# Products of the backward shift addition: from GpSimd to ScalarE

## The edit

ScalarE makes the eight products, each as an activation with a scale for each partition, spread among its other work of the stage KEYS. GpSimd keeps the eight additions and their order. The two buffers and the semaphores stay; product c waits for addition c-2 as before.

```diff
@@ ScalarE
-            for j in range(2):
-                take("k", j, k_own[:, 2 * j:2 * j + 2, :], ACT.Copy)
-                if j == 0:
-                    split_gk(SLOTS + 1)
-                split_chunk(j + 2)
-                if j == 0:
-                    own_soft_plus(0)
+            def spread_shift(c):
+
+                act.wait_ge(m_bwd_added, CS * SLOTS)
+                if c > 2:
+                    act.wait_ge(m_full[1], c - 2)
+                act.activation(shift_part[c % 2][:, :], m_sum[1][:, 0, :], ACT.Copy, scale=h_shift[:, c - 1:c]).then_inc(shift_spread, 1)
+
+            spread_shift(1)
+            spread_shift(2)
+            take("k", 0, k_own[:, 0:2, :], ACT.Copy)
+            split_gk(SLOTS + 1)
+            spread_shift(3)
+            split_chunk(2)
+            spread_shift(4)
+            spread_shift(5)
+            own_soft_plus(0)
+            spread_shift(6)
+            take("k", 1, k_own[:, 2:4, :], ACT.Copy)
+            spread_shift(7)
+            split_chunk(3)
+            spread_shift(8)
@@ GpSimd
-            pool.wait_ge(m_bwd_added, CS * SLOTS)
             for c in range(1, CS):
-                if c > 2:
-                    pool.wait_ge(m_full[1], c - 2)
-                pool.tensor_tensor(shift_part[c % 2][:, :], m_sum[1][:, 0, :], h_shift[:, c - 1:c].broadcast_to([P, DK]),
-                                   ALU.mult).then_inc(shift_spread, 1)
                 pool.wait_ge(shift_spread, c)
                 pool.tensor_tensor(m_sum[1][:, c, :], m_sum[1][:, c, :], shift_part[c % 2][:, :], ALU.add).then_inc(m_full[1], 1)
```

## What the kernel has to compute

```python
h = rms_norm(x, g_pre) * (1.0 + scale) + shift          # scale, shift, gate from silu(c) @ w_ada
p_in, p_gate, q, k, v, gla_gate, lr_f, lr_b, bg_pool, bg_gla = split(h @ w_in)
y_pool = ((multiscale_pool(p_in) @ pool_w) * pool_scale * silu(p_gate)) @ w_proj_pool
la_f, la_b = (log_sigmoid(lr @ gk_up + gk_bias) / 16 for both directions)
o_f = gla_chunked(q, k, v, la_f, include_diag=True)     # gated linear attention, 4 heads
o_b = flip(gla_chunked(flip(q), flip(k), flip(v), flip(la_b), False))
y_gla = (rms_norm(o_f + o_b, gla_norm_g) * silu(gla_gate)) @ w_proj_gla
out = (sigmoid(bg_pool) * y_pool + sigmoid(bg_gla) * y_gla) @ w_out
x = x + gate * rms_norm(out, g_post)
```

## Where the time went without the edit

| | |
|---|---|
| median of 2 runs | 639.31 us (633.15 and 645.47) |
| profiled execution | 636.91 us, span of its slowest core (core 2) 635.3 us |
| spans of the 8 cores | 622.3 to 635.3 us |
| busy: TensorE, VectorE, ScalarE, GpSimd | 560.9, 420.9, 314.8, 270.4 us |
| 304 to 345 us, core 2: the same four | 31.21, 35.50, 18.01, 32.11 us of 41 |
| GpSimd additions L1702, core 2 | 8 of 1279/1558/3141 ns (least, median, most), first start 307.1, last start 336.3 us and 1.28 us long |
| ScalarE, 128x512 slices: L973, L1048 at 304.56 us | 0.685 us mean, 0.60 us |
| ScalarE L1080 waiting for L1702 | 11.5 us, once |

### Its profile

One profiled execution on the slowest core, in us unless ns is written; L12 is line 12 of the kernel. 1 busy time (PEld: TensorE's weight loads), 2 busy tenths in 40 slices (PEclk: granted clock), 3 DMA queues, 4 the chain that ended last, 5 costly groups with the idle time before them and its releaser, 6 DMA issues.

```text
span 635.3 us, 10541 instructions; the slowest of 8 cores (622.3 to 635.3 us)
## 1 busy us (share of the span) xinstructions
PE 560.9 (88%) x3516; PEld 498.7 (78%) x3516; DVE 420.9 (66%) x526; ACT 314.8 (50%) x444; POOL 270.4 (43%) x174
## 2 busy tenths in 40 slices
PE   3769979999999999977678989998999898969993
PEld 0346768888888888756678989998999897969993
DVE  1465668888878888687996883645455766444662
ACT  2225746767676766544526452254566442422432
POOL 1005315556565665544993570792000655461000
PEclk9787979999999999988797989998999899989997
DMA  7994243544443433403235223453443666684611
GB/s 241 333 326 145 67 136 115 143 130 127 118 138 119 140 106 100 137 2 84 84 115 162 72 68 116 150 151 115 134 126 119 183 237 217 208 299 138 199 68 66
DMA packets 19540, 91.02 MB, mean 143 GB/s; under 512 B 3216, under 2 KB 3216, under 8 KB 12704
## 3 DMA queue, kind: packets, MB, share of 16 engines
q1 hardware_dynamic: 18624, 85.12, 42.1%
q0 software_dynamic: 576, 4.19, 2.1%
q10 hardware_dynamic: 288, 1.05, 0.6%
HBM read 89.30 MB, written 1.05 MB: 142 GB/s over the span
## 4 chain that ended last, share of the span: by engine, by line
PE 65%; DVE 10%; DMA 7%; issue 6%; ACT 5%; POOL 5%; ACTq 1%; DVEq 0%; POOLq 0%; SPq 0%
PE ps L704 9%; PE ps L705 9%; PE ps L706 9%; PE ps L643 4%; DMA gk_in<-gk 4%; PE ps L590 4%; PE ps L592 4%; PE ps L591 4%; PE ps L645 4%; PE ps L644 4%; DVE w_lo L1305 3%; POOL shift_part L1699 3%; DMA stage<-chunks 2%; POOL m_sum L1702 2%; PE ps L580 2%
## 5 line engine op out<-in xcount | busy, mean ns | idle before, releaser
L1305 DVE TENSOR_TENSOR w_lo<-stage,w_hi 128x2048 fp32r<-128x2048 f32 x41 | 108.3, 2644 | 89.7 <-ACT w_hi L964 89.6
L964 ACT ACTIVATE w_hi<-stage 128x2048 fp32r<-128x2048 f32 x41 | 78.4, 1911 | 124.0 <-PE ps L706 102.3
L704 PE MATMUL ps<-h_own_hi,w_hi 128*128 128x256 f32 (+1 forms) x384 | 112.7, 294 | 11.2 <-DVE w_lo L1305 9.8
L1664 POOL TENSOR_TENSOR m_sum<-m_sum,m_part 128x512 f32<-128x512 f32 x63 | 85.5, 1373 | 65.5 <-ACT m_part L973 65.4
L705 PE MATMUL ps<-h_own_lo,w_hi 128*128 128x256 f32 (+1 forms) x384 | 111.5, 290 | 0.0
L706 PE MATMUL ps<-h_own_hi,w_lo 128*128 128x256 f32 (+1 forms) x384 | 111.1, 289 | 0.0
L704 PEld LDWEIGHTS ps<-h_own_hi,w_hi 128*128 128x128 f32 x384 | 75.6, 197 | 12.6 <-issue 12.5
L706 PEld LDWEIGHTS ps<-h_own_hi,w_lo 128*128 128x128 f32 x384 | 75.6, 197 | 0.0
L705 PEld LDWEIGHTS ps<-h_own_lo,w_hi 128*128 128x128 f32 x384 | 75.2, 196 | 0.1
L973 ACT ACTIVATE m_part<-ps,scale_bwd 128x512 f32<-128x512 f32 x56 | 38.0, 685 | 40.7 <-DVE m_sum L1318 32.4
L643 PE MATMUL ps<-kw_hi,xn_hi 128*128 128x512 f32 x112 | 45.8, 409 | 5.0 <-ACT m_part L973 3.9
(11 more groups left out here) (260 smaller groups left out, 1553.4 us busy)
## 6 DMA issues: line engine op xcount, KB each, us to landing
stage<-chunks SPq DMA_DIRECT2D x41, 1024.0 KB, 5.8
xs<-xr SPq DMA_DIRECT2D x17, 512.0 KB, 5.9
ada_w<-ada SPq DMA_DIRECT2D x8, 1024.0 KB, 13.9
xt<-xt SPq DMA_DIRECT2D x16, 512.0 KB, 7.1
xr_s<-xr SPq DMA_DIRECT2D x13, 512.0 KB, 5.0
gate_w<-ada POOLq DMA_DIRECT2D x4, 1024.0 KB, 6.7
gk_in<-gk SPq DMA_DIRECT2D x9, 256.0 KB, 6.5
wk_in<-wk SPq DMA_DIRECT2D x4, 512.0 KB, 21.9
```

Source lines behind the costliest of these rows:

```text
L704: pe.matmul(bank, lhs[0], rhs[0], start=first, stop=False)
L964: act.activation(w_hi[n % 2][:, :, :], stage[n % STAGES][:, :, :], ACT.Copy).then_inc(chunk_hi, 1)
L1305: dve.tensor_tensor(w_lo[n % 2][:, :, :], stage[n % STAGES][:, :, :], w_hi[n % 2][:, :, :].bitcast(F32), ALU.subtract).then_inc(chunk_read ...
L1664: pool.tensor_tensor(m_sum[1][:, c, :], m_sum[1][:, c, :], m_part[n % 2][:, :], ALU.add).then_inc(m_bwd_added, 1)
```

## A guess before measuring

It took TensorE to wait for VectorE's low halves of weight chunks: some 4 us back on VectorE and 1 to 2 us by clock, a gain of about 5; 636.9 less 5 is 632 us, range 625 to 640.

## Measured

Run time went down by 1.5%.

The changed kernel takes 625.25 us in the median of 11 runs, the kernel before 636.68 us in 10 runs beside it. The ratio is 0.9851, with a 95% interval of 0.9814 to 0.9887: about 9.5 us of 636.7. Part of the executions of either kernel ran some per cent slower, at a lower granted clock on some of the cores; the medians hold them, the ratios leave them out. The profiled execution has spans of 615.5 to 622.7 us on its eight cores, where the kernel before had 622.3 to 635.3 us.

A forecast was written before the change was run, and what follows sets the result against it.

The forecast's parts named there:

- TensorE waits for VectorE, not for the sum's data: From about 304 to 345 us, TensorE waits for VectorE's low halves of weight chunks; its hole is 331 to 335.3 us.
- VectorE gets about 4 us back: Before the first values, VectorE's operations shorten with GpSimd half idle to 320 us, then silent: some 4 us.
- The additions: VectorE's four shift additions, 6.33 us beside GpSimd against 4.56 without: 1.5 us taken off.
- the three operations between them and the chunk: Three VectorE operations between the shift additions and the chunk before the hole: about 1.5 us taken off.
- A better clock behind the hole gives 1 to 2 us: TensorE's products behind the 331 to 335.3 us hole ran at clock 0.66, 8.5 us against 5.9; gain 1 to 2.
- These first two terms: VectorE's some 4 us, nearly closing the hole, plus 1 to 2 us by TensorE's better clock behind it.
- The products are hidden on ScalarE: Eight products add some 5 us to ScalarE, with 18 us of work in 41; 2 us high-half delays hide behind VectorE's queue.
- The 11.5 us that ScalarE waited for the backward sum are mostly not TensorE's: ScalarE's 11.5 us wait mostly does not delay TensorE, which first uses the backward sum at about 347 us.
- The gain of about 5 us stays: Later stages keep TensorE over 90% busy, so the gain of about 5 us carries to the kernel's end.

The follow-up runs named there:

- the kernel with the sum late: Changed kernel with GpSimd's last two backward additions held until VectorE wrote the first values' low half, one idle product ahead; 642.85 us, ratio 1.0109.

## Looking back

### Why the prediction found the direction and missed half of the gain

The prediction was 632 us, 5 us under the profiled 636.9, with a range of 625 to 640 and a chance of 0.89 for "within 2%". The kernel took 625.25 us, at the very edge of the range. The gain by the ratio is 9.5 us, 1.5%: within 2% as forecast, but about twice the 5 us.

**The main cause.** Taking eight products from GpSimd does two things for the stage between the far keys and the end of the own values, and the gain needs both. VectorE is no longer lengthened by GpSimd, so TensorE starts the first values 3.2 us earlier in the stage. The backward sum is complete at 321 us and not at 338 on the slowest cores, so that ScalarE's and VectorE's queues no longer stand still for it, and ScalarE's first decays, from which the queues run on to the chunk of the last values, begin 5.9 us earlier in the stage (34.3 us into it against 40.2, means over the cores). Together they shorten the stage from 84.2 to 75.6 us, 8.5 us before rounding. The first alone gains nothing at the last values: with GpSimd silent and the sum held back, the first values started 5.4 us earlier than before, and the last ones only 3.9, as much as the sum still was earlier. In the three kernels whose sum is late (the kernel before, this one, and one with idle products of GpSimd ahead of the last two backward additions) they start 37.9 us behind its end. The second alone gains little: with the sum early and GpSimd made busy by eight idle products, the stage was 2.6 us shorter than before (631.2 us in all, beside 639.35 for the kernel before on that chip). With the idle products ahead of the last two additions instead, so that GpSimd's work and the late sum were both back while ScalarE still made the real products, it was 0.2 us shorter.

**TensorE waits for VectorE, not for the sum's data: right.** The wait ahead of the first values was for the low half of a weight chunk, before and after. So was the wait ahead of the last values, but that low half was late by the sum.

**VectorE gets about 4 us back: nearly right, 3.2 reached TensorE.** The additions gave 0.5 us (6.33 to 5.82) where 1.5 had been put, the three operations between them and the chunk 2.2 us (2.06 to 1.21, 3.20 to 2.30, 1.64 to 1.23) where 1.5 had been put, the low half 1.1 us (3.35 to 2.29): 3.7 us on the slowest cores. Some 0.5 us went back at the start of the stage, where five of GpSimd's additions now follow one another without a pause (7.98 us): the first four forward additions took 4.81 us and not 4.56, the low half behind them 3.26 and not 3.02. The Trainium skill, in "SBUF — State Buffer", section "SBUF: two separate sides", states that a VectorE operation with two SBUF inputs and a GpSimd operation that reads SBUF take one pair of ports in turns, each for a whole instruction. The traces agree: one GpSimd product took 3.19 us where it started together with a low half of 2.27 us, and the same product took 1.04 us with VectorE idle; 1.04 + 2.27 is 3.31.

**A better clock behind the hole gives 1 to 2 us: nearly right, it was 2.2.** The hole shrank from 4.2 to 1.2 us, and the block behind it from 8.1 to 5.9 us. Three operations of VectorE put ahead of the low half, alone, made the block start 1.9 us later, and made it 1.9 us longer on top. These first two terms make 5.4 us, close to the 5 us of the forecast.

**The products are hidden on ScalarE: right.** They took 0.7 us each where 0.6 was estimated. With the products left out altogether the stage was 75.3 us long, against 75.6 with them. The last addition ended at 321.4 us where 320 was forecast.

**"The 11.5 us that ScalarE waited for the backward sum are mostly not TensorE's": this step failed.** It looked only at who reads the sum, at about 347 us on TensorE. It left out who stands behind it in the queues. ScalarE's wait held the high half of the second values' chunk until 338.6 us. VectorE stood 3.57 us for the split of the sum, and its decay differences came behind that. From the first of them to the start of the last values it took 31.9 us, by the decays on ScalarE and the next chunks on both engines. That chain, and not TensorE's own work, ended the second hole: the last values started 37.9 us behind the end of the sum. In the changed kernel the sum no longer matters there: ScalarE's decays start once TensorE is done with the first values, and the last ones start 30.2 us behind that.

**"The gain of about 5 us stays", as TensorE is over 90% busy later: this failed with it.** TensorE was indeed busy, 256.3 of the 275 us from 345 to 620 on core 2 of the kernel before, but the second hole lay in this stretch: 3.2 us, with 7.6 us for the block behind it. In the window from 372.5 to 375.5 us TensorE has 0.15 us of matmuls. It was not traced back to its cause, and so its 3.1 us (1.6 of hole, 1.5 of clock) were missing from the sum. Nor would the 5 us have stayed by the first effect alone: with the sum late, TensorE came to the last values earlier and waited 6.9 us there.

**Behind the stage.** The mean end of the cores is 10.7 us earlier: 0.5 lie ahead of the stage, which starts at 303.3 us and not at 303.8, 8.5 in it, and some 1.6 behind it. Part of the 1.6 lies where TensorE waits for the normalization of the first head's output, some 2 us in both kernels. Here are two windows on core 2 of the kernel before, and two on core 5 of the changed one:

```profile
430.00:432.50 2.50, 0.38 (x4) 0.20 (x4) 2.14 (x5) 2.05 (x2) 2.31 (x2) 1.00 0.34 128
432.50:437.50 5.00, 5.00 (x30) 5.00 (x31) 4.18 (x6) 2.92 (x5) 0.23 (x1) 0.66 0.31 67
```

```profile
422.00:424.50 2.50, 0.39 (x4) 0.23 (x3) 2.15 (x5) 2.21 (x2) 2.36 (x2) 1.00 0.63 262
424.50:429.50 5.00, 5.00 (x45) 5.00 (x44) 4.01 (x6) 2.65 (x5) 0.06 (x1) 1.00 0.17 29
```

The same hole is followed by half speed for most of 5 us in the one and by full speed in the other. The clock dipped there on six of eight cores before, and on none after. No run here changed this place alone, so the cause of these 1.6 us stays open.

### What to carry to other kernels

When an engine waits long for a result, do not only ask who reads the result: ask what stands behind the wait in that engine's queue, and in the queues of the engines that wait for those. Here an 11.5 us wait whose data was needed much later set the end of a hole 38 us behind it. Trace every hole of the bottleneck engine back, also those that the change does not touch: a gain ahead of one is worth only what the chain that ends that hole gains too, and each hole that closes may give back nearly as much again in clock. Where two chains meet, look for both: moving one alone may gain next to nothing (here 0 and 1.6 us at the last values by estimate, 7.0 together). And idle work is not free on GpSimd: eight products that nobody read made the stage 5.9 us longer, by what they did to VectorE beside them.

### What was not expected of the hardware

A granted clock of 0.81 held for a long stretch in the kernel with the sum late. These are windows from 400 to 540 us of that kernel, cores 1 and 2:

```profile
400.00:540.00 140.00, 132.38 (x1014) 129.31 (x1013) 79.89 (x101) 69.41 (x88) 59.79 (x31) 0.96 0.45 160
400.00:540.00 140.00, 135.87 (x945) 132.34 (x945) 76.27 (x100) 68.29 (x86) 49.68 (x28) 0.81 0.42 146
```

Core 2 was granted 0.81 for the whole stretch, and did 69 matmuls fewer in it than core 1 (1014 less 945); cores 3 to 7 had a mean of 0.81 in it as well. The Trainium skill, in "TensorE: Matmul & The Clock Gate", section "Seeing it yourself", tells of a current limiter that takes a whole die to 13/16 of the clock, which is 0.81. The level agrees; that it takes a whole die does not, as cores 0 and 1 of the same die were at 0.98 and 0.96. In two more of its four runs the same six cores had a mean clock of 0.90 to 0.92 over the whole kernel as in this one, in the fourth only cores 6 and 7. Why is open; the kernel before, beside it, had such a mean on two cores in some runs (0.904 and 0.897).

One forward addition of VectorE takes 1.14 us in the kernel before in its best stretch (4.56 for four), which looked like its own cost. With GpSimd silent it takes 0.74, as three of them do from 318.3 us on core 7 of the kernel with the sum late, where the one beside a GpSimd addition takes 1.76: a price read from rows in which both engines work already holds the contention.
